# Stick-breaking scores: two heads in two row halves of TensorE, or one head after the other over all rows

### Which function is being tuned?

```python
def rmsnorm(x, w):
    xf = x.astype(jnp.float32)
    y = xf * lax.rsqrt(jnp.mean(xf * xf, axis=-1, keepdims=True) + EPS)
    return y.astype(x.dtype) * w

def stick_breaking_attention(q, k, v, norm_w):
    """A[t,s] = sigmoid(z_ts) * prod_{s<j<t} (1 - sigmoid(z_tj)), s < t, z = q.k/sqrt(d)."""
    ...  # q, k, v as (batch, 16 heads, SEQ, 64)
    def block(args):
        qblk, start = args
        zz = jnp.einsum("bhqd,bhkd->bhqk", qblk, kh).astype(jnp.float32) * scale
        t_idx = start + jnp.arange(SB_BLOCK, dtype=jnp.int32)
        causal = s_idx[None, :] < t_idx[:, None]
        lnb = jnp.where(causal, jax.nn.log_sigmoid(-zz), 0.0)
        excl = lax.cumsum(lnb, axis=3, reverse=True) - lnb
        A = jnp.where(causal, jnp.exp(jax.nn.log_sigmoid(zz) + excl), 0.0)
        return jnp.einsum("bhqk,bhkd->bhqd", A.astype(vh.dtype), vh)
    ...

def reference(x, mem, ...):
    for l in range(DEPTH):  # DEPTH = 1, SEQ = 512, D_MODEL = 1024
        h = rmsnorm(x, norm_mix_w[l])
        proj = h @ w_in[l]
        z, xbc, dt_raw = proj[..., :o1], proj[..., o1:o2], proj[..., o2:o3]
        q, k, v = proj[..., o3:o4], proj[..., o4:o5], proj[..., o5:]
        y_ssd = ssd_mixer(z, xbc, dt_raw, ...)
        y_sb = stick_breaking_attention(q, k, v, sb_norm_w[l])
        x = x + jnp.concatenate([y_ssd, y_sb], axis=-1) @ w_out[l]
        h = rmsnorm(x, norm_mem_w[l])
        m = rmsnorm(mem, norm_memkv_w[l])
        x = x + memory_cross_attention(h, m, w_mq[l], w_mk[l], w_mv[l], w_mo[l])
        h = rmsnorm(x, norm_ffn_w[l])
        x = x + conv_glu_ffn(h, w_up[l], conv_ffn_w[l], conv_ffn_b[l], w_down[l])
    return rmsnorm(x, norm_final_w)
```

### Which lines change?

The query tiles get a second slot: q_hi and q_lo hold head 0 in slot 0 with zeros on partitions 64 to 127, and head 1 in slot 1 with zeros on partitions 0 to 63. GpSimd writes the zeros once, ahead of the first pair. The casts to q_hi (ScalarE) and the subtractions for q_lo (VectorE) become two instructions of 64 partitions each. The scores go by heads: all blocks of head 0, then all of head 1, each matmul over 128 rows with the pair's whole key tile as weights. The mask is added after the three products of a block and no longer ahead of all, and each bank waits for its own release by the head before, and reports its own completion.

```diff
--- before.py
+++ after.py
@@ -169,8 +169,8 @@
         sc = sb("sc", [P, 12, NT * HEADS], stack=small)
         small.close()
         dtT, acsT = yt[0:HEADS, 0:SEQ], xsk[0:HEADS, 0:SEQ]
-        q_hi = sb("q_hi", [P, SEQ], F32R, one)
-        q_lo = sb("q_lo", [P, SEQ], F32R, one)
+        q_hi = sb("q_hi", [P, 2, SEQ], F32R, one)
+        q_lo = sb("q_lo", [P, 2, SEQ], F32R, one)
         k_hi = sb("k_hi", [P, SEQ], F32R, one)
         k_lo = sb("k_lo", [P, SEQ], F32R, one)
         v_hi = sb("v_hi", [P, NT, 3, HD], F32R, one)
@@ -558,6 +558,13 @@
 
             pool.wait_ge(s["ssd_rms"], 1)
             pool.wait_ge(s["w_lo_ok"], 16 + 2)
+            for n, t in enumerate((q_hi, q_lo)):
+                if n:
+                    pool.wait_ge(s["pad_ok"], 2)
+                pool.memset(t[HD:P, 0, :].bitcast(F32), 0.0).then_inc(s["pad_ok"], 1)
+                pool.wait_ge(s["pad_ok"], 2 * n + 1)
+                pool.memset(t[0:HD, 1, :].bitcast(F32), 0.0).then_inc(s["pad_ok"], 1)
+            pool.wait_ge(s["pad_ok"], 4)
             for t in (v_hi, v_lo):
                 pool.memset(t[:, :, 1, :].bitcast(F32), 0.0).then_inc(s["pad_ok"], 1)
 
@@ -718,9 +725,10 @@
             def q_evac(p):
                 tile_done(act, U_QK + p, 0)
                 if isinstance(p, int) and p == 0:
-                    act.wait_ge(s["pad_ok"], 2)
+                    act.wait_ge(s["pad_ok"], 6)
                 act.wait_ge(s["z_mm"], 6 * p + 6)
-                copy_scaled(q_hi[:], ps[:, 0], HD ** -0.5).then_inc(s["q_hi_ok"], 1)
+                copy_scaled(q_hi[0:HD, 0], ps[0:HD, 0], HD ** -0.5).then_inc(s["q_hi_ok"], 1)
+                copy_scaled(q_hi[HD:P, 1], ps[HD:P, 0], HD ** -0.5).then_inc(s["q_hi_ok"], 1)
 
             def k_evac(p):
                 tile_done(act, U_QK + p, 1)
@@ -733,7 +741,7 @@
                 n = 2 * p + e
                 for c, j in enumerate(ORDER):
                     o, w = CHUNK[j]
-                    act.wait_ge(s["z_mm"], 6 * p + 2 * c + e + 1 + 6)
+                    act.wait_ge(s["z_mm"], 3 * n + c + 1 + 6)
                     act.wait_ge(s["p_ok"], 3 * n + c + 1)
                     step.did(act.activation(work[:, e, o:o + w], ps[:, z_bank(e, j), 0:w], ACT.Abs))
                 step.settle()
@@ -1144,8 +1152,9 @@
 
 
             def q_lo_part(p):
-                dve.wait_ge(s["q_hi_ok"], p + 1)
-                scaled_minus_hi(q_lo[:], ps[:, 0], HD ** -0.5, q_hi[:]).then_inc(s["q_ok"], 1)
+                dve.wait_ge(s["q_hi_ok"], 2 * p + 2)
+                scaled_minus_hi(q_lo[0:HD, 0], ps[0:HD, 0], HD ** -0.5, q_hi[0:HD, 0]).then_inc(s["q_ok"], 1)
+                scaled_minus_hi(q_lo[HD:P, 1], ps[HD:P, 0], HD ** -0.5, q_hi[HD:P, 1]).then_inc(s["q_ok"], 1)
 
             def k_lo_part(p):
                 dve.wait_ge(s["k_hi_ok"], p + 1)
@@ -1188,7 +1197,7 @@
                 if not last:
                     q_lo_part(p + 1)
 
-            dve.wait_ge(s["pad_ok"], 2)
+            dve.wait_ge(s["pad_ok"], 6)
             q_lo_part(0)
             k_lo_part(0)
             pair(0, first=True)
@@ -1567,31 +1576,28 @@
                 zv_unit(4 + c, range(NT - 1, NT))
 
 
-            def scores(p):
-
-                pe.wait_ge(s["q_ok"], p + 1)
-                pe.wait_ge(s["k_ok"], p + 1)
-                pe.wait_ge(s["prob_ok"], 6 * p + 6)
-                for j in ORDER:
-                    for e in range(2):
-                        for b in BLOCKS[j]:
-                            o = (b == 3) * WID[2]
-                            if b == 3:
-                                mm(ps[:, z_bank(e, j), o:o + 2 * P], ident_b[:], neg_b[:], False, False, True)
-                            else:
-                                mm(ps[:, z_bank(e, j), o:o + P], ident_b[:], neg_b[:, P:2 * P], True, False, True)
+            def scores(p, e):
+
+
+                n = 2 * p + e
+                if e == 0:
+                    pe.wait_ge(s["q_ok"], 2 * p + 2)
+                    pe.wait_ge(s["k_ok"], p + 1)
                 for c, j in enumerate(ORDER):
+                    bank = z_bank(e, j)
+                    pe.wait_ge(s["prob_ok"], 3 * n + c + 1)
                     for b in BLOCKS[j]:
                         o = (b == 3) * WID[2]
+                        dst = ps[:, bank, o:o + WID[b]]
                         key = slice(b * P, (b + 1) * P)
-                        for kk, qq in ((k_hi, q_hi), (k_hi, q_lo), (k_lo, q_hi)):
-                            ins = []
-                            for e in range(2):
-                                rows = slice(e * HD, (e + 1) * HD)
-                                ins.append(mm(ps[:, z_bank(e, j), o:o + WID[b]], kk[rows, key], qq[rows, START[b]:],
-                                              False, False, True))
-                    for e in range(2):
-                        ins[e].then_inc(s["z_mm"], 1)
+                        mm(dst, k_hi[:, key], q_hi[:, e, START[b]:], b != 3, False, True)
+                        mm(dst, k_hi[:, key], q_lo[:, e, START[b]:], False, False, True)
+                        mm(dst, k_lo[:, key], q_hi[:, e, START[b]:], False, False, True)
+                        if b == 3:
+                            ins = mm(ps[:, bank, o:o + 2 * P], ident_b[:], neg_b[:], False, False, True)
+                        else:
+                            ins = mm(ps[:, bank, o:o + P], ident_b[:], neg_b[:, P:2 * P], False, False, True)
+                    ins.then_inc(s["z_mm"], 1)
 
             def stick_sums(p, e):
 
@@ -1627,7 +1633,7 @@
 
             def flip_memory():
                 pe.wait_ge(s["mem_scaled"], MB)
-                pe.wait_ge(s["q_ok"], PAIRS)
+                pe.wait_ge(s["q_ok"], 2 * PAIRS)
                 for b in range(4):
                     if b == 1:
                         pe.wait_ge(s["prob_ok"], 3 * (HEADS - 1) + 6)
@@ -1639,7 +1645,8 @@
                     ins.then_inc(s["mtr_mm"], 1)
 
             def pair(p, u0=None, i=0, first=False):
-                scores(p)
+                scores(p, 0)
+                scores(p, 1)
                 if not first:
                     attend(p - 1, 1)
                 if u0 is not None:
```

### What does the profiler show before the change?

The page is one execution under the profiler, slowest core; times in us unless marked ns, Lnnn a source line. Parts: engine busy times, 40 slices in busy tenths (PEclk is TensorE's granted clock), DMA queues, the critical chain, the costliest instruction groups (busy, mean ns, idle before and its releaser), DMA issues.

```text
span 1176.3 us, 14455 instructions
## 1 busy us (share of the span) xinstructions
PE 1068.4 (91%) x5103; PEld 872.9 (74%) x5103; DVE 635.9 (54%) x809; ACT 531.4 (45%) x720; POOL 416.2 (35%) x125
## 2 busy tenths in 40 slices
PE   4999998888888897698999999999999999979997
PEld 4886875676777776567888887878777777778786
DVE  4442579657777777637421336447777777740002
ACT  5545423367666666354332235344455445521212
POOL 3424544321222221335444341343434343433531
PEclk9999999899999988799999999999999999989999
DMA  6323222311111111224423231223232323122231
GB/s 202 108 74 137 96 91 72 101 43 36 36 36 36 36 36 36 72 72 144 135 80 107 72 108 36 71 72 108 71 107 71 107 71 107 53 72 90 93 104 71
DMA packets 107245, 96.19 MB, mean 82 GB/s; under 512 B 4469, under 2 KB 92873, under 8 KB 106697
## 3 DMA queue, kind: packets, MB, share of 16 engines
q1 hardware_dynamic: 106345, 94.10, 25.9%
q10 hardware_dynamic: 864, 1.60, 0.4%
HBM read 93.55 MB, written 2.13 MB: 81 GB/s over the span
## 4 chain that ended last, share of the span: by engine, by line
PE 38%; DVE 24%; ACT 10%; issue 7%; DVEq 1%; ACTq 1%; POOL 0%; POOLq 0%
PE ps L1378 37%; DVE u_acc L1346 11%; DVE s_hi L1161 4%; ACT w_hi L601 2%; DVE work L1160 2%; ACT work L742 2%; ACT u_acc L953 1%; ACT work L738 1%; DVE u_acc L1354 1%; DVE s_lo L984 1%; DVE b_lo L984 1%; ACT L748 1%; DVE u_pad L1341 1%; ACT ff_hi L959 1%; PE ps L1439 1%
## 5 line engine op out<-in xcount | busy, mean ns | idle before, releaser
L510 POOL TENSOR_TENSOR w_lo<-w_raw,w_hi 128x2048 fp32r<-128x2048 f32 x80 | 373.2, 4666 | 503.9 <-ACT w_hi L601 476.3
L1378 PE MATMUL ps<-a_hi,w_hi 128*128 128x512 f32 (+1 forms) x648 | 255.2, 394 | 12.4 <-POOL w_lo L510 10.0
L1378 PE MATMUL ps<-a_hi,w_lo 128*128 128x512 f32 (+1 forms) x648 | 252.4, 390 | 0.0
L1378 PE MATMUL ps<-a_lo,w_hi 128*128 128x512 f32 (+1 forms) x648 | 252.2, 389 | 0.0
L601 ACT CAST w_hi<-w_raw 128x2048 fp32r<-128x2048 f32 x80 | 152.4, 1905 | 149.6 <-PE ps L1378 149.5
L1346 DVE SCALAR_TENSOR_TENSOR u_acc<-u_pad,par,u_acc 128x512 f32<-128x512 f32 x88 | 142.1, 1635 | 34.1 <-ACT u_acc L953 27.7
L1378 PEld LDWEIGHTS ps<-a_hi,w_hi 128*128 128x128 f32 (+1 forms) x648 | 120.8, 186 | 45.3 <-issue 17.5
L1378 PEld LDWEIGHTS ps<-a_hi,w_lo 128*128 128x128 f32 (+1 forms) x648 | 120.9, 187 | 26.5
L1378 PEld LDWEIGHTS ps<-a_lo,w_hi 128*128 128x128 f32 (+1 forms) x648 | 120.9, 187 | 25.7 <-issue 0.2
L1378 PE MATMUL ps<-w_hi,ff_hi 128*128 128x512 f32 x176 | 69.8, 397 | 1.1 <-POOL w_lo L510 1.1
L567 POOL TENSOR_TENSOR v_lo<-vx,v_hi 128x512 fp32r<-128x512 f32 x8 | 11.8, 1472 | 164.1 <-ACT v_hi L764 161.5
(11 more groups left out here) (275 smaller groups left out, 2047.2 us busy)
## 6 DMA issues: line engine op xcount, KB each, us to landing
w_raw<-in_w_in SPq DMA_DIRECT2D x44, 512.0 KB, 4.7
w_raw<-in_w_up SPq DMA_DIRECT2D x44, 512.0 KB, 4.9
w_raw<-in_w_down SPq DMA_DIRECT2D x20, 512.0 KB, 4.8
w_raw<-in_w_out SPq DMA_DIRECT2D x16, 512.0 KB, 4.2
seg<-acs_dram SPq DMA_DIRECT2D x4, 1024.0 KB, 7.0
w_raw<-in_w_mv SPq DMA_DIRECT2D x8, 512.0 KB, 4.3
w_raw<-in_w_mk SPq DMA_DIRECT2D x8, 512.0 KB, 4.5
w_raw<-in_w_mq SPq DMA_DIRECT2D x8, 512.0 KB, 4.3
```

What stands on the lines that cost most here:

```text
L510: pool.tensor_tensor(w_lo[:, parity], raw[:, parity], w_hi[:, parity].bitcast(F32), ALU.subtract).then_inc(s["w_lo_ok"], 1)
L1378: return pe.matmul(dst, stationary, moving, start=start, stop=stop, skip_group_check=loose)
```

### How long did it take before?

| what | value |
|---|---|
| median of 3 runs | 1179.51 us (1178.02 to 1181.77) |
| the profiled execution's own time | 1178.02 us |
| its span | 1176.3 us |
| TensorE (PE) busy | 1068.4 us, 91% |
| VectorE (DVE) busy | 635.9 us, 54% |
| ScalarE (ACT) busy | 531.4 us, 45% |
| GpSimd (POOL) busy | 416.2 us, 35% |
| mean granted TensorE clock | 0.969 of full |

### What was expected?

It took a ring through four engines, about 29 us per head pair, as the bound. Seven turns give 3.2 us, the start about 1, the last pair gives back 0.4: about +4 us, 1183.5 us, range 1177 to 1190.

### What happened to the run time?

The edit cost 0.65% of the run time.

With the change the kernel took 1187.63 us in the median (1185.74 to 1191.26), 1.0065 times the time of the kernel before (95% interval 1.0046 to 1.0085). It is slower, by about 7.7 us (the ratio rests on more executions of both kernels than the median of three given above for the kernel before).

The account below looks back on a forecast made before the run.

Parts of the forecast that it names:

- The extra work of TensorE falls into its wait: TensorE's score stage: some 1.7 us more per pair, 13 us in all, mostly inside the 2.89 us wait for s_lo.
- the 24 score matmuls of a head: TensorE's score stage: each 512-column matmul needs its own 0.23 us step, so these should take about 1.9 us.
- GpSimd's start stays where it was: GpSimd's w_lo subtraction in the pair loop: its start, and the end of VectorE's stalled cast, would not move.
- an earlier first head: Scores in the pair loop: head 0 ready an estimated 0.4 us sooner.
- a second q_hi cast of 0.59 us: ScalarE ahead of w_hi: q_hi becomes two instructions of about 0.59 us each.
- q_lo puts the next scores 0.45 us later: VectorE behind the stall: q_lo as two instructions of about 0.68 us delays scores 0.45 us per pair, 3.2 over seven turns.
- about 1 us for the start: Start of the kernel: about 1 us added by q_lo twice and the memsets.
- the last pair give back 0.4 us: Last head pair: gives back 0.4 us of the added time.
- The way to a faster kernel: VectorE's cast slips ahead of GpSimd's subtraction, saving some 1.6 us per pair, about 1169 us; chance of faster 0.17.

### Why the prediction had the right sign and too small a size

**The main cause.** The loop over the head pairs is a ring: VectorE's cast ends with GpSimd's subtraction of the weights' lo part; VectorE works on to q_lo; q_lo releases the scores; the scores feed ScalarE's Abs, Exp and Ln; ScalarE then casts q_hi and behind it the weights; and this releases GpSimd's subtraction. The change puts a second instruction into this ring at two places, for q_hi and for q_lo, and one turn of the loop grew from 29.27 to 30.28 us. With both instructions in two parts and nothing else changed, the kernel before took 1188.8 us, 1.0096 times its time; with all of the change but q in one part and without zeros (the scores then mix both heads, TensorE's work is the same), it took 1177.24 us, 0.9982 times. So the slowdown is the two-part q, and the longer score stage costs nothing on the whole.

**The extra work of TensorE falls into its wait: right.** The forecast was that a score stage with one head after the other takes 1.7 us more per pair, most of it inside TensorE's wait for s_lo (the lo part of the softplus) of the second head. (Its 1.9 us for "the 24 score matmuls of a head" fits the 12 that a head has; 24 are those of a pair.) It was 2.1 us (4.89 against 2.79 us), partly because the first product of a block, which follows the short mask, moves on only after 0.20 us where the next ones take 0.12. The wait for s_lo took up 1.64 us of it, from 2.89 to 1.25 us, and the rest had room because s_lo itself came 0.43 us later behind the start of the scores (22.01 us, 341.82 to 363.83, against 21.58 us, 337.27 to 358.85). The Trainium skill, in "TensorEngine Tiling (Array Packing)", section "Key Properties", says that different tiles can load weights and multiply in parallel; the trace before agrees, with two 64-row matmuls of 512 columns per 0.23 us.

**GpSimd's start stays where it was: wrong, and this is the step that was mis-sized.** The prediction set 0.4 us gained by an earlier first head against a second q_hi cast of 0.59 us, and called them even. The cast cost more: the next instruction on ScalarE started 1.23 us behind q_hi in place of 0.49, so 0.74 us. The gain was less: the third Abs waits for the last bank of head 0, and Exp started 3.38 us behind the first score instruction (341.82 to 345.20) in place of 3.60 (337.27 to 340.87), so 0.22 us. The Exp of head 0 before and after:

```profile
340.87 1.57 ACT L742 ACTIVATE work<-work 128x512 f32<-128x512 f32 x3
```

```profile
345.20 1.57 ACT L750 ACTIVATE work<-work 128x512 f32<-128x512 f32 x3
```

The difference, about 0.5 us per turn, is missing in the forecast. With the q_hi cast alone in two parts the kernel before took 1183.92 us, 0.62% more, although q_hi is not read until far later. Three of its five turns were about 0.6 us longer for this; two were 1.5 us longer: in the first of them TensorE made most of the second head's sums and part of the products with the values at the lower clock (0.50 granted from 391.00 to 397.00 us), which held up the scores.

**q_lo puts the next scores 0.45 us later: right in kind, too small.** The second instruction took its full 0.72 us (1.40 against 0.68). The forecast of 0.45 us is what is left of that when the 0.27 us from q_lo's end to the scores before count as room. They are not: after the change, where TensorE does wait for q_lo, the scores still follow 0.23 us behind its end (341.59 to 341.82). Before, the scores began right behind the last product with the values, which the wait for q_lo would have allowed 0.04 us sooner:

```profile
337.03 0.40 PE L1378 MATMUL ps<-p_hi,v_lo 128*128 128x512 f32 x1
```

So 0.04 us of the 0.72 was room, and 0.68 us was added. Summed: 0.74 and 0.68 us added, 0.22 saved by the earlier Exp and about 0.1 by the shorter subtraction, make 1.1 us where 0.45 was forecast. Against the four even turns before (29.22 us) the turn measured 1.06 us more; in the mean of five it is 1.01 us, as the fifth before took 29.50 us at a granted clock of 0.88.

**The ends of the loop.** The forecast allowed about 1 us for the start; the first pair's weight subtraction came 1.92 us later. Its scores began 0.59 us later (247.07 against 246.48), behind the two-part q_lo. Its score stage ran at a granted clock of 0.65 (0.64 before) and took 7.13 us in place of 4.08, which put the last Abs of head 0 another 0.56 us later, 1.15 us in all (251.82 against 250.67), so here the longer stage did cost time. The remaining 0.77 us is one more two-part q_hi. With six turns at 1.0 us that makes 8.0 us up to the last turn's subtraction. The forecast let the last pair give back 0.4 us; in the profiled executions GpSimd's first work behind the last pair came 8.87 us later (497.89 against 489.02), so nothing was given back there. The comparison of the timed runs gives 7.7 us in all where 4 were forecast.

**The way to a faster kernel did not open, by a little.** The prediction's other case was that VectorE's cast slips ahead of GpSimd's subtraction. The gap between the two starts shrank from 0.91 us (353.07 to 353.98) to 0.15 us (358.16 to 358.31), and the cast still came second. The earlier first head had no part in that: with all of the change but q in one part the gap was 0.90 us (353.26 to 354.16), as cast and subtraction both follow the same Exp. It shrank because the second q_hi cast held GpSimd back. The Trainium skill, in "SBUF — State Buffer", section "Who interferes with whom", says that casts can enter a mode that takes the port pair shared with GpSimd, and that whoever issues first holds it for the whole instruction. The traces agree: the cast ends 0.29 us after the subtraction (363.05 against 362.76), and with half of GpSimd's subtraction left out of the changed kernel the cast shrank from 4.74 to 2.53 us and the kernel took 1170.36 us in place of 1187.63, 0.9945 times the kernel before. Whether the cast would go through if it came first was not tried.

### What carries over to other kernels?

Follow a loop's chain of waits once around and ask of every added instruction whether it lies on that ring, also when its own result is wanted much later: what stands behind it in the program of its engine may be what the ring waits for. An instruction over half of the partitions cost as much here as one over all of them (1.20 us for two against 0.59 for one on ScalarE, 1.40 against 0.68 on VectorE), so splitting one by partitions doubles it. TensorE, busy for 91% of the span, could take on 2.1 us per pair for nothing in the turns of the loop, since the ring and not its work set them. Look at the granted clock of each turn before a difference is put down to an instruction: at the lower clock TensorE itself came to hold up the scores, and two turns with the q_hi cast in two parts took 0.9 us more than the others.

### What did the runs show of the hardware beside this?

Alternating between 64-row score matmuls and 128-row mask matmuls is dear. With the heads in turn on 64 rows and a mask behind each block, the step from the third product over the mask to the next block took 0.36 us, against 0.16 us where all used 128 rows, and the kernel took 1203.42 us, 1.0228 times the kernel before. That time is not the alternation's alone, as part of that score stage also ran at a lower clock: the granted clock was 1.00 from 347.87 to 353.50 us and 0.55 on average from 353.50 to 357.20 us, near the lower of the two levels, 1.2 GHz, and TensorE had been busy without a gap in the stretch before it fell. The Trainium skill says in "TensorEngine Tiling (Array Packing)", section "Key Properties", that changing the tiling mode drains TensorE. The trace agrees, with 0.2 us for each pair of changes.
